# Streaming-encoder layer: tokens, memory, cached keys and conv states laid out turned in DRAM; first three projection blocks on unscaled tokens; products on zeros first

## The diff under test

The host lays out `x_cols` (norm weights and turned tokens), `mem_cols` (turned memory), `keys` (turned cached keys), `conv_cols` (conv states and taps by channel), `vectors` (small tables) and `w_cols` (the pieces of `w_in`, each partition's 16 KB in one run, by block and then by row tile). The new conv states are written as they lie on the chip, and the host turns them. The products that turned these are gone. The tokens are still loaded untransposed as well, for the squares and the residual. The norm's weights are multiplied into the turned tokens in SBUF; blocks 0 to 2 use these unscaled tokens, and VectorE multiplies their results by the inverse norm. TensorE spreads that inverse norm over the partitions from three diagonal tiles, in the middle of block 2, and later blocks use `xnT`, which eight VectorE passes write. The memory's inverse norm is applied to the keys and values as they leave PSUM. Three products on zeros come before block 0. The diff, cut to its core:

```diff
+        def column_tile(slot, c, t):
+            return ring[:, slot, (c * KT8 + t) * P:(c * KT8 + t + 1) * P]
...
+        xwT = xw[:, 8:].rearrange("p (t n) -> p t n", t=KT8)
...
+        RAW, WARM, SQUARED = 3, 3, KT8 // 2
...
+            def token_columns(k):
+                a, b = (8 + 2 * TOK * k if k else 0), 8 + 2 * TOK * (k + 1)
+                dma(xw[:, a:b], A["x_cols"][:, a:b]).then_inc(xt_in[k], 16)
+
+            def first_piece(a, b, signal):
+                dma(ring[:, TRUNK_SLOT[0], a * P:b * P], trunk[0][:, a * P:b * P]).then_inc(signal, 16)
+
+            token_columns(0)
+            token_columns(1)
+            token_columns(2)
+            first_piece(4, 8, w0_in[1])
+            token_columns(3)
+            first_piece(8, 16, S["cols_in"])
+            dma(h[:, 0, :], A["x_prompt"][0, 0:P, :]).then_inc(x_in[0], 16)
+            dma(h[:, 1, :], A["x_prompt"][0, P:2 * P, :]).then_inc(x_in[1], 16)
+            first_piece(16, 24, S["cols2_in"])
+            dma(cst[:, 0:2 * P], A["consts"][:, 0:2 * P]).then_inc(S["cst"], 16)
             dma(h[:, 2, :], x_s).then_inc(x_in[2], 16)
-            dma(norms[:, 0:KT8], A["norm1_w"][0].rearrange("(p t) -> p t", t=KT8)).then_inc(S["rout_in"], 16)
-            for k, signal in enumerate((S["cols_in"], loaded[TRUNK_SLOT[0]])):
-                cols = slice(256 * k, 256 * k + 256)
-                dma(piece(TRUNK_SLOT[0])[:, :, cols], trunk[0][:, :, cols]).then_inc(signal, 16)
...
-            dma(mem, A["mem_prompt"][0].rearrange("(a p) d -> p a d", p=P)).then_inc(S["early_in"], 16)
+            dma(cw[:, :], A["conv_cols"]).then_inc(S["conv_in"], 16)
+            first_piece(24, 32, loaded[TRUNK_SLOT[0]])
             trunk_piece(1)
-            dma(norms[:, 16:24], A["mem_norm_w"][0].rearrange("(p t) -> p t", t=KT8)).then_inc(S["vec_in"], 16)
...
-            dma(wab[:, :, :], win[:, :, 1536:1568]).then_inc(S["vec_in"], 16)
-            for n in (2, 3, 4, 5, 6):
+            dma(mem, A["mem_prompt"][0].rearrange("(a p) d -> p a d", p=P)).then_inc(S["mem_in"], 16)
+            dma(rd[:, 4096:6144], A["mem_cols"]).then_inc(S["mem_in"], 16)
+            dma(vec[:, :], A["vectors"]).then_inc(S["vec_in"], 16)
+            dma(cst[:, 2 * P:CONST_WIDTH], A["consts"][:, 2 * P:CONST_WIDTH]).then_inc(S["vec_in"], 16)
+            for n in (2, 3, 4):
                 trunk_piece(n)
-
-            sp_.wait_ge(S["xtr"], 5)
-            dma(kc, A["cache_mem_k"][0].rearrange("s (m p) h d -> p s m (h d)", p=P)).then_inc(S["early_in"], 16)
+            sp_.wait_ge(S["ss"], SQUARED + 5)
+            dma(vc, A["cache_mem_v"][0].rearrange("s (m p) h d -> p s m (h d)", p=P)).then_inc(S["vc_in"], 16)
+            for n in (5, 6):
+                trunk_piece(n)
+
+            sp_.wait_ge(S["co"], 1)
+            dma(kT[:, :, 0:NSEQ, :].rearrange("p b s m -> p b (s m)"), A["keys"]).then_inc(S["vc_in"], 16)
             sp_.wait_ge(S["pjev"], PJ_MQ)
-            sp_.wait_ge(S["nsum"], 2)
...
             for n in (7, 8):
                 trunk_piece(n)
             sp_.wait_ge(S["co"], 2)
             dma(states, A["state_dn"][0].rearrange("s h k v -> k s h v")).then_inc(S["st_in"], 16)
+            dma(A["out_conv"], co[:, :]).then_inc(S["corout"], 16)
             trunk_piece(9)
...
-            def tokens_turned(t):
-
-                pe.wait_ge(S["xs"], t + 1)
-                src = xs[:, t, :] if t < 3 else xs_mem[:, t - 3, :]
-                b = 2 * t if t < 3 else 4 + 2 * (t - 3)
-                for k in range(KT8):
-                    last = tr(bank(b + k // 4)[:, (k % 4) * P:(k % 4 + 1) * P], src[:, k::KT8])
-                last.then_inc(S["xtr"], 1)
-
-            def weights_in(n, c=0):
-                if n == 0 and c < 2:
-                    pe.wait_ge(S["cols_in"], 16)
+            def weights_in(n, c=3):
+                if n == 0 and c in (1, 2):
+                    pe.wait_ge(S["cols_in" if c == 1 else "cols2_in"], 16)
                     return
                 pe.wait_ge(loaded[TRUNK_SLOT[n]], 16 * TRUNK_SLOT[:n + 1].count(TRUNK_SLOT[n]))
...
-            def columns_of(q, n, c, order=range(KT8)):
-
-                weights_in(n, c)
-                bank_free(q)
-                for t in order:
-                    if q == 0 and t == 0:
-                        pe.wait_ge(S["xTa"], 3)
-                    last = mm(bank(pj_bank(q))[:, 0:TOK], piece(TRUNK_SLOT[n])[:, t, c * P:(c + 1) * P], xnT[:, t, :],
-                              start=(t == order[0]), stop=(t == order[-1]))
-                last.then_inc(S["pj"], 1)
+            def columns_of(q, n, c, t0=0, t1=KT8):
+
+                x = xwT if q < RAW else xnT
+                if t0 == 0:
+                    if q:
+                        weights_in(n, c)
+                    bank_free(q)
+                for t in range(t0, t1):
+                    if q == 0:
+                        if t % 4 == 0:
+                            pe.wait_ge(w0_in[t // 4], 16)
+                        pe.wait_ge(S["xv" if t % 2 else "ss"], t // 2 + 1)
+                    elif q == RAW:
+                        pe.wait_ge(S["xv"], KT8 // 2 + t + 1)
+                    last = mm(bank(pj_bank(q))[:, 0:TOK], column_tile(TRUNK_SLOT[n], c, t), x[:, t, :],
+                              start=(t == 0), stop=(t == KT8 - 1))
+                if t1 == KT8:
+                    last.then_inc(S["pj"], 1)
...
+            pe.wait_ge(S["mean"], 1)
+            for k in range(WARM):
+                mm(bank(7)[:, 0:TOK], xn[:, 0:P], xn[:, 0:TOK], start=True, stop=True)
+            columns_of(0, 0, 0)
+            columns_of(1, 0, 1)
+            columns_of(2, 0, 2, 0, 3)
             pe.wait_ge(S["cst"], 16)
+            pe.wait_ge(S["mean"], 1 + TILES + 1)
             for t in range(TILES):
-                tokens_turned(t)
-            pe.wait_ge(S["xT"], 3)
-            pe.wait_ge(S["xTa"], 1)
-            columns_of(0, 0, 0, order=(4, 5, 6, 7, 0, 1, 2, 3))
-            columns_of(1, 0, 1)
-
-            pe.wait_ge(S["early_in"], 80)
-            for c in range(12):
-                tr(bank(6)[:, c * 28:(c + 1) * 28], cwr[:, c * P:(c + 1) * P], 28)
-            for c in range(2):
-                last = tr(bank(6)[:, 336 + c * 19:336 + (c + 1) * 19], scr[:, c * P:(c + 1) * P], 19)
-            last.then_inc(S["cwtr"], 1)
-
-            for q in range(2, NQKV):
+                last = mm(bank(6)[:, t * P:(t + 1) * P], ones, diag[:, t, :], start=True, stop=True)
+            last.then_inc(S["abp"], 1)
+            columns_of(2, 0, 2, 3, KT8)
+
+            for q in range(RAW, NQKV):
                 if q == 8:
-                    pe.wait_ge(S["vec_in"], 96)
-                    pe.wait_ge(S["cwT"], 1)
+                    pe.wait_ge(S["vec_in"], 32)
                     norm_sums(0)
                 columns_of(q, q // 4, q % 4)
 
             pe.wait_ge(S["nadd"], 1)
-            tokens_turned(3)
-            tokens_turned(4)
 
...
-            pe.wait_ge(S["xT"], 4)
+            pe.wait_ge(S["xv"], KT8 // 2 + KT8 + 1)
             weights_in(3)
             memory_columns(0)
...
             pe.wait_ge(S["co"], 1)
             pe.wait_ge(S["nadd"], 2)
-            for c in range(12):
-                last = tr(bank(4 + c // 4)[0:27, (c % 4) * P:(c % 4 + 1) * P], cov[:, c, :])
-                if c % 4 == 3:
-                    last.then_inc(S["cotr"], 1)
-
-            def keys_turned(i):
-
-                s = (8, 0, 1, 2, 3, 4, 5, 6, 7)[i]
-                if i >= 3:
-                    pe.wait_ge(S["kT"], i - 2)
+
+            def prompt_keys_turned():
+
                 for b in range(2):
                     for m in range(2):
-                        src = kc[:, s, m, b * P:(b + 1) * P] if s < 8 else kvp[:, m, b * P:(b + 1) * P]
-                        last = tr(bank((0, 6, 7)[i % 3])[:, (2 * b + m) * P:(2 * b + m + 1) * P], src)
+                        last = tr(bank(0)[:, (2 * b + m) * P:(2 * b + m + 1) * P], kvp[:, m, b * P:(b + 1) * P])
                 last.then_inc(S["ktr"], 1)
...
                     columns_of(q, 6, q - PJ_GATE)
 
             pe.wait_ge(S["pjev"], PJ_SC)
-            keys_turned(0)
+            prompt_keys_turned()
             branch_columns(17)
             pe.wait_ge(S["kT"], 1)
-            pe.wait_ge(S["cor"], 3)
             scores(0)
-            pe.wait_ge(S["early_in"], 96)
-            for i in range(1, 9):
-                keys_turned(i)
             branch_columns(18)
-            pe.wait_ge(S["kT"], 9)
...
-            nc.scalar.dma_start(cst[:, 0:P], A["consts"][:, 0:P]).then_inc(S["cst"], 16)
-            act.wait_ge(S["init"], 1)
+            nc.scalar.dma_start(ring[:, TRUNK_SLOT[0], 0:4 * P], trunk[0][:, 0:4 * P]).then_inc(w0_in[0], 16)
+            act.wait_ge(S["mean"], 1)
             f(small[:, 61:62], small[:, 60:61], ACT.Sqrt)
+
+            def x_weighted(t):
+
+                act.wait_ge(xt_in[0], 16)
+                act.wait_ge(xt_in[t // 2], 16)
```

(188 more changed lines are left out.)

94 lines of the change are left out of this document (31 added, 63 removed).

## The computation

```python
xn = rmsnorm(x, norm1_w)                       # x * rsqrt(mean(x*x) + EPS) * w
proj = xn @ w_in                               # 1024 -> 6152 columns
q, k, v, a, b, dn_gate, sc_b, sc_c, sc_h, mq, g_dn, g_sc, g_mem = split_in(proj)
qkv, new_dn_conv = causal_conv(concat(q, k, v), dn_conv_buf, dn_conv_w)   # width 4, state carried
q, k, v = split(silu(qkv))                     # l2norm of q and k, then the gated delta rule
y_dn, new_dn_state = delta_net(q, k, v, a, b, dn_gate, dn_state)
conv_out, new_sc_conv = causal_conv(sc_c * sc_h, sc_conv_buf, sc_conv_w)  # width 3
y_sc = sc_b * conv_out
mk, mv = split(rmsnorm(mem, mem_norm_w) @ w_mem_kv)    # prompt; samples: cached keys and values
y_mem = softmax(mq @ mk.T / 8) @ mv            # 4 heads, 256 memory tokens
merged = sigmoid(g_dn) * (y_dn @ w_br[:512]) + sigmoid(g_sc) * (y_sc @ w_br[512:768]) + sigmoid(g_mem) * (y_mem @ w_br[768:])
h = x + merged @ w_o
y = rmsnorm(h + moe(rmsnorm(h, norm2_w)), final_norm_w)   # top 4 of 32 experts, each 3 x 4 MB of weights
```

## Where the time went without the edit

| What | Before |
| --- | --- |
| Median of three runs | 1398.4 us (1398.38 to 1399.32) |
| The profiled execution's own time | 1398.08 us |
| Its span in the trace | 1396.2 us |
| Granted TensorE clock, mean | 0.995 |
| TensorE busy | 1337.4 us, 96% |
| VectorE busy | 463.5 us, 33% |
| ScalarE busy | 236.6 us, 17% |
| DMA moved | 455.21 MB, mean 326 GB/s |
| Chain that ended last | TensorE 71%, DMA 25%, VectorE 2%, ScalarE 1% |

### One profiled run, no edit

The page is one execution under the profiler, slowest core; times in us unless marked ns, Lnnn a source line. Parts: engine busy times, 40 slices in busy tenths (PEclk is TensorE's granted clock), DMA queues, the critical chain, the costliest instruction groups (busy, mean ns, idle before and its releaser), DMA issues.

```text
span 1396.2 us, 16576 instructions
## 1 busy us (share of the span) xinstructions
PE 1337.4 (96%) x7269; PEld 671.5 (48%) x7269; DVE 463.5 (33%) x867; ACT 236.6 (17%) x472; POOL 0.2 (0%) x4
## 2 busy tenths in 40 slices
PE   7999999999999999999999999999999999899896
PEld 5656667655554543443434434444343443434432
DVE  3575264263112342233232231322223222232233
ACT  4434231130001210110111111011010110101112
POOL 0000000000000000000000000000000000000000
PEclk9999999999999999999999999999999999999999
DMA  9343431011917799999999999999999999999994
GB/s 339 131 134 127 121 70 63 0 61 61 312 70 321 297 424 432 430 432 429 429 433 428 431 430 430 431 430 429 430 433 430 428 432 428 431 431 431 425 427 188
DMA packets 61179, 455.21 MB, mean 326 GB/s; under 512 B 15124, under 2 KB 26553, under 8 KB 44848
## 3 DMA queue, kind: packets, MB, share of 16 engines
q1 hardware_dynamic: 60960, 454.05, 79.0%
q10 hardware_dynamic: 144, 0.07, 0.0%
HBM read 449.46 MB, written 4.64 MB: 325 GB/s over the span
## 4 chain that ended last, share of the span: by engine, by line
PE 71%; DMA 25%; DVE 2%; ACT 1%; issue 0%; ACTq 0%; DVEq 0%
PE ps L1171 30%; DMA sb_slots<-in_w_up_dram 17%; PE ps L825 9%; PE ps L631 9%; DMA sb_slots<-in_w_down_dram 8%; PE ps L1142 4%; PE ps L602 3%; PE ps L839 3%; PE ps L1051 3%; PE ps L1210 2%; PE ps L674 1%; DVE sb_h L2232 1%; PE ps L920 1%; PE ps L1233 1%; PE ps L930 0%; DVE sb_xg L2161 0%
## 5 line engine op out<-in xcount | busy, mean ns | idle before, releaser
L1171 PE MATMUL ps<-sb_slots,sb_xg 128*64 128x512 f32 x2044 | 456.8, 599 | 20.2 <-DMA sb_slots<-in_w_up_dram 15.3
L1171 PEld LDWEIGHTS ps<-sb_slots,sb_xg 128*64 128x64 f32 x2044 | 142.0, 138 | 288.2 <-issue 258.6
L1171 PE MATMUL ps<-sb_slots,sb_hidT 128*64 128x512 f32 x992 | 219.1, 594 | 7.2 <-DMA sb_slots<-in_w_down_dram 6.9
L1171 PEld LDWEIGHTS ps<-sb_slots,sb_hidT 128*64 128x64 f32 x992 | 73.1, 137 | 140.1 <-issue 139.7
L825 PE MATMUL ps<-sb_xn,sb_ring 128*128 128x384 f32 x384 | 132.6, 491 | 0.0
L631 PE MATMUL ps<-sb_xn,sb_ring 128*128 128x384 f32 x384 | 126.3, 487 | 0.8 <-DVE sb_xn L1776 0.8
L2194 DVE TENSOR_TENSOR sb_hg<-ps,sb_biases 128x512 f32<-128x512 f32 x32 | 22.1, 691 | 292.3 <-PE ps L602 292.3
L631 PEld LDWEIGHTS ps<-sb_xn,sb_ring 128*128 128x128 f32 x384 | 72.1, 190 | 49.6 <-DVE sb_xn L1776 1.1
L825 PEld LDWEIGHTS ps<-sb_xn,sb_ring 128*128 128x128 f32 x384 | 71.1, 190 | 48.8 <-issue 3.6
L2232 DVE TENSOR_TENSOR sb_h<-sb_h,ps 128x512 f32<-128x512 f32 x90 | 56.5, 683 | 104.3 <-PE ps L1210 104.2
L1142 PEld LDWEIGHTS ps<-sb_onehot,sb_xn 128*128 128x128 f32 x720 | 81.5, 192 | 12.2 <-issue 12.2
(11 more groups left out here) (332 smaller groups left out, 1058.3 us busy)
## 6 DMA issues: line engine op xcount, KB each, us to landing
sb_slots<-in_w_down_dram SPq DMA_DIRECT2D x26, 4096.0 KB, 31.1
sb_slots<-in_w_gate_dram SPq DMA_DIRECT2D x25, 4096.0 KB, 34.8
sb_slots<-in_w_up_dram SPq DMA_DIRECT2D x17, 4096.0 KB, 33.0
sb_slots<-in_w_up_dram SPq DMA_DIRECT2D x29, 2048.0 KB, 30.6
sb_slots<-in_w_gate_dram SPq DMA_DIRECT2D x13, 2048.0 KB, 15.7
sb_ring<-in_w_in_dram SPq DMA_DIRECT2D x11, 2048.0 KB, 9.8
sb_slots<-in_w_down_dram SPq DMA_DIRECT2D x9, 2048.0 KB, 33.7
sb_slots<-in_w_down_dram SPq DMA_DIRECT2D x6, 1024.0 KB, 22.3
```

The lines of the kernel that those rows point to most:

```text
L1171: last = mm(o, x(k), columns(kind if kind != "up1" or k >= 4 else "up", w, i, j), start=(k == 0), stop=(k == KT8 - 1))
```

## On the chip

The edit saved 1.1% of the run time.

| What | Before | After |
| --- | --- | --- |
| Median | 1398.39 us (1398.27 to 1399.32, 4 runs) | 1383.7 us (1381.95 to 1385.42, 4 runs) |
| Ratio after to before, 95% interval | | 0.9893 (0.988 to 0.9905) |
| The profiled execution's own time | 1398.08 us | 1382.0 us |
| Its span | 1396.2 us | 1379.9 us |
| TensorE busy | 1337.4 us | 1328.7 us |

A forecast was written before the change was run, and what follows sets the result against it. TensorE was taken to bound the first 130 us, with the gain reaching the end. Terms of 9.3 + 1.8 + 1.3 + 3.2 + 0.2 = 15.8 us led to a forecast of 1382.5 us, range 1376 to 1389.

The forecast's parts named there:

- where the memory was turned: Memory's turning on TensorE, behind the first blocks: vanishes, 1.79 us, counted as 1.8 us.
- the last two conv turns: Last two turns of conv states on TensorE: their removal gives about 0.2 us.
- That the gain would reach the end: Expert weight stream, from slice 15 on: starts when TensorE frees the buffers, so it should move up whole.
- The start: First four blocks: block 0 starts at 5 us, the fourth at about 21 instead of 30.3, 9.3 us earlier.
- The products on zeros: Before block 0: they fill the wait for the token load; no gain of their own counted.
- The cached keys: Keys' turning, paced by ScalarE for 4.03 us, vanishes; 3.2 us counted, since the softmax must hide under one block.
- The conv states: Twelve of the sixteen turns at 107.73 us vanish, about 1.3 us of 1.75.
- The rival forecast: Extra token and memory loads starve blocks two to four, VectorE's passes delay convolutions: about 1402 us; chance of slower 0.05.

## Looking back

### Why the prediction was right, and which terms were mis-sized

The main cause: TensorE, which set the pace until the expert stage, got there 14.8 us earlier, at 457.04 us instead of 471.84, above all because its first three blocks run on unscaled tokens and no longer wait for the norm's scale; and the end followed. By stretch, from landmarks of the two traces: 8.0 us up to the end of the first eight blocks (forecast 9.3), 1.8 where the memory was turned (forecast 1.8), 0.4 where the conv states were turned (1.3), 4.2 where the cached keys were turned (3.2), and 0.4 behind that (0.2, for the last two conv turns, which took 0.22). The mechanism was right; that the sum came so close, 15.8 us forecast against 14.8, is in part luck, since the terms missed in both directions.

The profiled executions took 1398.08 and 1382.0 us, 16.1 apart: 14.8 by the start of the expert stage and 1.3 behind it, with the last stores. That the medians, 1398.39 and 1383.7 us, are 14.7 apart is partly chance, since the four runs after the change lie near 1382.0 and near 1385.4 us, two at each.

**That the gain would reach the end.** The forecast read the stream of expert weights as starting when TensorE frees the buffers. That holds. The queue that issues these loads waited for TensorE's output product for 44.1 us before the change and for 44.2 after, and its first issues of expert weights are 14.8 us apart. Timelines of the queue, before and after:

```profile
411.67 0.81 SPq L479 DMA_DIRECT2D sb_slots<-in_w_gate_dram  x2
```

```profile
396.87 0.82 SPq L496 DMA_DIRECT2D sb_slots<-in_w_gate_dram  x2
```

Over the kernels before and after and six variants, the first expert product lay anywhere from 457.04 to 474.41 us, and the profiled time from there to the end stayed between 924.8 and 927.0 us. So no later wait took back or added more than those 2.2 us. In that stage the weights stream at 426 to 435 GB/s in nearly every slice. The Trainium skill's page "DMA: Bandwidth & Descriptors", in "Where 436 GB/s comes from", gives 435 GB/s as the ceiling of the ports into SBUF; the slices here lie at it.

**The start: forecast 9.3 us, measured 8.0.** Block 0 was expected at 5 us and began at 5.95: the turned tokens landed at 5.11, where the token load before had landed at 4.56, and one multiplication by the norm's weights of 0.62 us on ScalarE follows. The spreading of the scale took 0.67 us of TensorE's time within block 2; the forecast had counted only a pause for the scale itself, which came at 17.7 us, within its 16 to 18, and stopped nothing. Block 3 so began at about 22.3 us (19.11 plus ten of 90 instructions that took 29.03) instead of 21.

**What made the start faster.** The blocks on unscaled tokens. With blocks 0 to 2 put back on scaled tokens, and everything else kept, block 0 waited for the scale until 20.76 us and the kernel took 1399.76 us, no faster than before the change. With scaled tokens and the loads reordered in favour of the scale it took 1392.75 us, and the first eight blocks ended 2.4 us later than before the change, mostly because they ran slowly at first (43.98 us instead of 41.75). The turned layout thus makes the early start possible, since block 0 needs no square, root and turning, but without blocks that can run ahead of the scale it loses time at the start. How much unscaled blocks would bring with the tokens still turned by TensorE wasn't run. The scale comes from a second copy of the tokens that lands behind the first (the squares of its third tile begin at 15.6 us), and three blocks of 5.2 us cover that wait almost exactly: the last of the diagonal tiles that spread it is there at 17.7 us, and TensorE, coming at 18.4, doesn't wait.

**The products on zeros.** With these three products alone taken away, the end of the first eight blocks and the expert stage both came 1.9 us later: the first 38 instructions of the blocks took 14.43 us instead of 12.49. The forecast had the zeros only fill the wait and gave no reason for blocks at full pace from the first product; without the zeros the start's gain would have been 6.1 us.

**The cached keys: forecast 3.2 us, measured 4.2.** Of the 4.03 us of ScalarE's copies the forecast kept back 0.8 for a softmax that wouldn't hide under one block. It hides whole: block 18 takes 5.36 us and the turning of the probabilities follows at once. Before the change TensorE spent about 3.7 us on these turns ahead of block 18 (115.7 to 119.4 us) and then waited 0.5 us for the softmax, which stood behind ScalarE's copies; both are gone. With the keys turned again on TensorE the expert stage started 4.6 us later and the kernel took 1387.01 us.

**The conv states: forecast 1.3 us, measured 0.4.** The forecast took twelve sixteenths of 1.75 us; the four turns that stayed take 0.63 us, so the twelve were worth 1.1. They were gone, but behind them stood a wait that they had covered: ScalarE's copy of the queries, 0.50 us in the chain and 0.66 with its hand-overs, before the prompt's keys can be turned.

**The rival forecast, 1402 us from loads that starve the blocks and passes that hold up the convolutions.** The forecast gave no sum for it. TensorE waited for no transfer between the start of block 0 and the expert stage, and for VectorE no longer than before. The DMA moved 378 GB/s in the first 30 us, against 326 before, while it carried the tokens and the memory twice. With w_in as it is given it moved 344 GB/s, and the expert stage began only 0.7 us later, so the layout of the weights was not what carried the gain.

What stays open is the spread of the changed kernel's runs, 1381.95 to 1385.42 us. The profiled run is of the lower pair, and its last stores were held up in their queue by about 1 us less than those of the kernel before; what the upper pair waited for wasn't traced.

### What to carry to other kernels

A scale that commutes with a product can be applied behind it: start the first blocks on raw operands, and size their number by the time that the scale needs (here three blocks of 5.2 us for a scale at 17.7 us). A layout that removes work is worth what the next wait behind that work leaves of it: look in the chain for what the removed work was covering (0.66 us of 1.1 here), and for what it was holding up (the softmax behind the keys' copies). Where a long stage streams at a fixed rate and starts when an earlier stage frees its buffers, its start time is a better measure of a small change than the total, which wandered by 3.5 us.

### What the runs showed of the hardware

TensorE's first products in these runs went at half pace while the row of the granted clock stood at 1.00. With all blocks on scaled tokens, the untransposed tokens loaded first and no products on zeros, the weight loads of block 0 (timeline: start, us, engine, line, what) come 0.64 us apart, against 0.32 from 20.5 us on (eleven in 3.52 us):

```profile
15.38 0.34 PEld L642 LDWEIGHTS ps<-sb_xn,sb_ring 128*128 128x128 f32 x1 [0.30 <-issue]
16.02 0.34 PEld L642 LDWEIGHTS ps<-sb_xn,sb_ring 128*128 128x128 f32 x1 [0.30 <-issue]
16.66 0.34 PEld L642 LDWEIGHTS ps<-sb_xn,sb_ring 128*128 128x128 f32 x1 [0.30 <-DVE sb_xn L1755]
```

VectorE's passes that write these tokens take 0.48 us for two such loads, so they don't set that pace. It is the pace that the lower of the clock's two levels, 1.2 GHz instead of 2.4, would give: with blocks 0 to 2 on scaled tokens and the loads in the changed order, the loads also come 0.64 us apart from 21.5 to 24.7 us, and there the row does read 0.50. The Trainium skill's page "TensorE: Matmul & The Clock Gate", in "What's actually happening", says that the half rate is the default until activity lifts it; the pace of the products agrees, and the clock's row at the start of these traces doesn't show it.

In the second of these two kernels TensorE had worked on zeros for 4.2 us and then idled, and the row shows the fall: 0.95 from 5 to 10 us and 0.50 from 10 to 25. So zeros helped most where real work followed them at once: they saved 1.9 us ahead of unscaled blocks. Ahead of an idle stretch of 5.5 us, with the untransposed tokens loaded first, eight blocks took 43.98 us with them and 44.54 without, 0.6 us.
